# Final norm of two tiles written to another arena, the next tile's loads issued in turn with the stores

**Trace summary.** How to read it: one execution, slowest core, us unless ns; L and a number is a source line. 1 busy time by engine, 2 the same in 40 slices (tenths; PEclk the granted TensorE clock), 3 DMA queues, 4 the chain that set the end, 5 groups by cost and what they waited for, 6 DMA issues and landing times.

```text
span 2285.5 us, 38718 instructions; the slowest of 8 cores (2272.4 to 2285.5 us)
## 1 busy us (share of the span) xinstructions
PE 2026.1 (89%) x12058; PEld 972.2 (43%) x12058; DVE 1170.2 (51%) x2770; ACT 758.6 (33%) x1480; POOL 214.6 (9%) x401
## 2 busy tenths in 40 slices
PE   5887998889988898959999879999899999898997
PEld 2433444334333344424334334444455554444554
DVE  3675455544465435436564644555455554555323
ACT  2323233331335225323333413333223432453111
POOL 1001011010122201111111111000000000000000
PEclk9997999999999999979999879999999999999998
DMA  9987788699776879874566565453433234232333
GB/s 195 215 182 147 212 212 201 163 231 190 219 212 191 224 199 210 191 202 162 189 207 186 175 207 194 164 164 127 146 111 98 94 118 112 91 100 63 115 131 107
DMA packets 128391, 380.27 MB, mean 166 GB/s; under 512 B 19744, under 2 KB 23968, under 8 KB 128160
## 3 DMA queue, kind: packets, MB, share of 16 engines
q1 hardware_dynamic: 84592, 248.80, 34.2%
q0 software_dynamic: 43600, 129.00, 26.6%
HBM read 332.78 MB, written 104.60 MB: 191 GB/s over the span
## 4 chain that ended last, share of the span: by engine, by line
PE 67%; DVE 15%; issue 7%; ACT 5%; DMA 4%; SPq 1%; DVEq 1%; POOL 0%; ACTq 0%; POOLq 0%
PE pb L529 65%; ACT arL L541 3%; DVE arL L554 2%; PE pb L535 2%; DVE arL L563 2%; DVE hT L554 2%; DVE stat L554 1%; DVE stat L806 1%; DVE Sst L554 1%; DMA xT<-xTp 1%; DVE arL L551 1%; DVE stat L557 1%; DMA arG<-st_in 1%; DVE arG L554 1%; SPq L572 1%
## 5 line engine op out<-in xcount | busy, mean ns | idle before, releaser
L529 PE MATMUL pb<-hT,wf 128*128 128x512 bf16 x2816 | 660.8, 385 | 22.5 <-DVE arF L554 4.5
L529 PEld LDWEIGHTS pb<-hT,wf 128*128 128x128 bf16 x2816 | 269.3, 99 | 348.7 <-issue 67.7
L529 PE MATMUL pb<-arF,wf 128*128 128x512 bf16 x1408 | 323.7, 381 | 7.3 <-ACT arL L541 2.3
L529 PE MATMUL pb<-wl,hT 128*128 128x512 bf16 (+1 forms) x1152 | 250.6, 370 | 7.5 <-DVE Sst L554 4.1
L541 ACT ACTIVATE arL<-pb 128x512 bf16<-128x512 f32 (+2 forms) x262 | 188.8, 733 | 190.6 <-PE pb L529 145.6
L551 DVE TENSOR_TENSOR xT<-pb,xT 128x512 f32<-128x512 f32 x160 | 109.4, 689 | 215.1 <-PE pb L529 214.8
L554 DVE SCALAR_TENSOR_TENSOR arF<-arF,pb 128x512 f32<-128x512 f32 (+1 forms) x176 | 120.5, 686 | 181.7 <-ACT arF L541 120.5
L541 ACT ACTIVATE arF<-pb 128x512 f32<-128x512 f32 (+1 forms) x192 | 114.7, 600 | 268.5 <-PE pb L529 263.8
L529 PEld LDWEIGHTS pb<-arF,wf 128*128 128x128 bf16 x1408 | 134.4, 98 | 161.9 <-issue 15.2
L529 PE MATMUL pb<-hT,wl 128*128 128x512 bf16 x800 | 197.4, 393 | 3.4 <-DVE arL L554 1.6
L529 PE MATMUL pb<-arL,wl 128*128 128x512 bf16 (+1 forms) x832 | 193.4, 385 | 2.1 <-ACT arL L541 2.1
(11 more groups left out here) (98 smaller groups left out, 1969.9 us busy)
## 6 DMA issues: line engine op xcount, KB each, us to landing
wl<-wbd SPq DMA_DIRECT2D x123, 512.0 KB, 4.8
wf<-wbd SPq DMA_DIRECT2D x120, 512.0 KB, 4.4
wf<-wbd SPq DMA_DIRECT2D x96, 352.0 KB, 3.3
arG<-st_in POOLq DMA_DIRECT2D x128, 256.0 KB, 4.9
srs<-arG POOLq DMA_DIRECT2D x128, 256.0 KB, 3.5
wl<-wt POOLq DMA_DIRECT2D x41, 512.0 KB, 11.1
wbd<-wl SPq DMA_DIRECT2D x41, 512.0 KB, 14.3
wf<-wt POOLq DMA_DIRECT2D x40, 512.0 KB, 8.9
```

Of the source, the lines that this page charges most:

```text
L529: S.op("pe", lambda e: e.matmul(out, lhsT, rhs, start=start, stop=stop), r, w, d)
```

**Old kernel.**

| | before |
|---|---|
| median of 3 runs | 2289.22 us (2285.49 to 2292.04) |
| the profiled execution: time, span of its slowest core | 2286.51 us, 2285.5 us |
| spans of the eight cores | 2272.4 to 2285.5 us |
| TensorE (matmul) busy | 2026.1 us, 89% |
| VectorE, ScalarE, GpSimd busy | 1170.2, 758.6, 214.6 us |
| mean rate of the DMA | 166 GB/s over the span |
| chain that ended last | TensorE 67%, VectorE 15%, issue 7%, ScalarE 5%, DMA 4% |

**Task.**

```python
for layer in range(DEPTH):
    hp = rms_norm(xp, norm_mix[layer])
    ...                                   # mixer: yp
    xp = xp + yp
    xp = xp + swiglu(rms_norm(xp, norm_ffn[layer]), ffn_w1[layer], ffn_w3[layer], ffn_w2[layer])
y_prompt = rms_norm(xp, norm_final)
```

**Modification.** For all tiles the final norm writes chunks 0 to 6 of y to the feed-forward arena, which is reset for it, and chunk 7 to x as before. For tiles 0 and 1 the stores of y are issued by GpSimd instead of SyncE, on a semaphore of their own, and behind each store GpSimd issues the load of the same chunk of tile t+2. `swap` loads nothing any more and has one step less. Tiles 2 and 3 store from SyncE as before.

```diff
             def load_x(t):
+                for kc in range(KC):
+                    load_xc(t, kc)
+
+            def load_xc(t, kc):
                 cx = pcx[t % 2]
-                for kc in range(KC):
-                    dma("sp" if t < 2 else "pool", cx.xT[:, kc, :], xin_p[kc][:, t * TT:(t + 1) * TT], [], [cx.xb[kc]], f"x{t}{kc}")
+                dma("sp" if t < 2 else "pool", cx.xT[:, kc, :], xin_p[kc][:, t * TT:(t + 1) * TT], [], [cx.xb[kc]], f"x{t}{kc}")
...
-            def norm(cx, gi, P, to_x=False, after=None):
+            def norm(cx, gi, P, to_x=False, after=None, outs=None):
...
-                    stt(dst[:, kc, :NT], cx.xT[:, kc, :NT], gain(gi, kc), b2[:, :NT], ALU.mult, ALU.mult,
-                        [cx.xb[kc], bb2, spb], [db[kc]])
+                    dv, dvb = (dst[:, kc, :NT], db[kc]) if outs is None else outs(kc)
+                    stt(dv, cx.xT[:, kc, :NT], gain(gi, kc), b2[:, :NT], ALU.mult, ALU.mult,
+                        [cx.xb[kc], bb2, spb], [dvb])
...
             def fin(t, P):
                 cx = pcx[t % 2]
+                ys = []
+
+                def outs(kc):
+                    if not ys:
+                        AF_.reset()
+                        for _ in range(KC - 1):
+                            ys.append((AF_.alloc("y", [128, TT], F32), AF_.buf("y")))
+                        ys.append((cx.xT[:, KC - 1, :], cx.xb[KC - 1]))
+                    return ys[kc]
 
                 def after(kc):
-                    dma("sp", yout_p[kc][:, t * TT:(t + 1) * TT], cx.xT[:, kc, :], [cx.xb[kc]], [], "yout")
-                return norm(cx, 4, P, to_x=True, after=after)
+                    dma("pool" if t < 2 else "sp", yout_p[kc][:, t * TT:(t + 1) * TT], ys[kc][0], [ys[kc][1]], [], "youtp" if t < 2 else "yout")
+                    if t < 2:
+                        load_xc(t + 2, kc)
+                return norm(cx, 4, P, to_x=True, after=after, outs=outs)
...
             def swap(t, P):
-                load_x(t)
-                yield
                 yield from norm(pcx[t % 2], 0, P)
...
-                if name in ("yout", "srp", "ko") or name.startswith("sn") or name.startswith("b"):
+                if name in ("yout", "youtp", "srp", "ko") or name.startswith("sn") or name.startswith("b"):
```

**Estimate beforehand.** TensorE is busy for 89% of the span but waits for data where the change acts. Gains of 4 to 6 us (tile 2) and 3 to 5 (tile 3), together about 9, reordering 5 either way: 2280 us, 2267 to 2293 eight times in ten.

**After the run.** Run time went up by 1.3%.

The kernel became slower: 2321.38 us median against 2290.63 us for the kernel before in the same comparison, ratio 1.0129 with a 95% interval of 1.0108 to 1.0149. (Executions in which one die ran disturbed are left out of every ratio here, but not of the medians; without them these two are 2318.40 and 2289.22 us.) The profiled execution's slowest core, core 7, spans 2317.4 us; the slowest before, core 3, spanned 2285.5 us. On core 7 in both, the span is 2317.4 us against 2282.2 us and TensorE is busy for 2032.1 us against 2019.9 us, so about two thirds of the extra time is waiting, and the rest is longer busy time at a mean granted clock of 0.945 against 0.952.

The account below looks back on a forecast made before the run.

Parts of the forecast that it names:

- everything else: Whole kernel: bytes, matmuls and the last two tiles' stores stay nearly the same; stream ordering shifts, 5 us either way.
- The gain at the passage from tile 0 to tile 2: At tile 2: earlier last chunk, and the other chunks' squares already done, take 4 to 6 us off the path.
- the load of chunk 7 waited for all eight stores: Chunk 7 still leaves from x; GpSimd issues sixteen transfers at about 0.53 us each, some 9 us.
- the last chunk, forecast 3 to 5 us earlier: Last x chunk loaded for the next tile: lands 3 to 5 us earlier, as loads of seven chunks overlap stores.
- the forecast of 3 to 5 us: At tile 3's first norm: the early loads take 3 to 5 us off the path.
- The other side: Strongest way to a slower kernel: last chunk no earlier, weights late, reordering costs; about 2297 us; slower had 0.12.
- the new order of the streams: Greedy ordering of the two streams shifts: 5 us either way; in the slower case the reordering costs.
- Sharing: Stores and loads share full DMA engines and one GpSimd queue: last chunk no earlier, weights late; part of 2297 us.
- Shares of 88% to 97%: DMA engines 94%, 88% and 97% busy in the waiting stretches, so overlap gains less than a store's 6.5 us landing.

**Why the prediction was wrong.**

The forecast was 2280 us, faster by 0.4%; the kernel took 2321.38 us, slower by 1.3%.

**The main cause: two waits that nobody wrote.** After the change each multiply of the final norm of tiles 1 and 3 that writes the arena waits for the store just issued. On core 7, the slowest, this made tile 1's eight multiplies 29.4 us long instead of 5.35, and tile 3's 20.0 instead of 5.36. So the passage from tile 1 to tile 3 (from the first of these multiplies to the matmuls that spread the new tile's norm) took 45.7 us instead of 32.7, and the kernel's end, from tile 3's first multiply on, 28.6 us instead of 13.6. In the mean of the eight cores the two are 11.3 and 14.7 us longer, and the spans 27 us. With a semaphore for each tile's stores, and the order of all instructions kept, the kernel took 2291.59 us, 0.9989 of the kernel before (0.9961 to 1.0017). With tile 3's stores alone on their own semaphore it took 2311.74 us: the end was mended, tile 1 was not.

The waits made tile 1's multiplies 24.0 us longer but the passage only 13.0 us. The chains of core 7 show where the other 11 us went: before, all eight loads came behind the last store (6.04 us from its issue to its landing, and 11.11 us for the load that decided); after, seven loads had gone out between the multiplies, and behind the last multiply only chunk 7's store (3.70 us) and load (4.23 us) were left.

**Which step failed.** The prediction said that everything else, the stores of the last two tiles among it, stays nearly the same, and put no wait at the multiplies. It counted what the arena frees (x, for early loads) and not what the arena brings: a record of who read it last. For tile 0 that record holds only feed-forward work, so the first final norm runs without a wait. From then on it holds the store semaphore, and since the kernel's wait on a DMA semaphore is for all counted on it so far, an old store is waited for by way of the newest. The rule stood in the description of the kernel before, and GpSimd's 40.30 us of waiting for a store ahead of its first load showed such a wait; it was applied to chunk 7's load and not to the multiplies. The Trainium skill, in DMA: Bandwidth & Descriptors, section "Why a DMA increments its semaphore by 16 and not by 1", says why a scheduler may not wait for less than the whole count, and advises: "One semaphore per in-flight slot, not one per stream." It gives stale data as the reason; here the same sharing cost time, 29.8 us between the two medians.

**The gain at the passage from tile 0 to tile 2, forecast at 4 to 6 us, was 0.7 us in the mean of the eight cores** (1.1 us on core 7; from 4.7 us shorter to 3.1 us longer). The step was mis-sized. No false wait acts there, and the loads did start early. But the load of chunk 7 waited for all eight stores, as forecast, and the last of these took 13.39 us from issue to landing on core 7, where the last store before had taken 7.97 (11.43 to 14.25 against 5.65 to 8.40 over the eight cores). So the last chunk, forecast 3 to 5 us earlier, landed 25.5 us after the first multiply on core 7, and 25.7 us before the change. With all of y in the arena, so that no load waits for a store, the passage was 27.7 us in the mean of the cores, against 29.8 us with that wait (both with a semaphore for each tile's stores); the kernel took 2286.47 us, 0.9969 of the kernel before (0.9938 to 1.0000). With the eight loads then also issued ahead of the eight stores the passage was 20.4 us, and the kernel took 2272.45 us, 0.9930 of the kernel before (0.9899 to 0.9961). So it is the order of stores and loads in the one queue, more than the wait of chunk 7's load, that kept the gain away. At the passage to tile 3, without the false wait, the cores were 0.4 to 6.5 us faster than before, 3.1 us in the mean: the forecast of 3 to 5 us was near, for a kernel that the change did not make.

**The other side, as forecast, was 2297 us**, by shared DMA engines, the one queue and the new order of the streams. Sharing was real, but it only ate the gain. The order cost nothing that can be measured: with that same order and single-tile semaphores the kernel was level with the kernel before. So the loss came by a way that was not on the list.

**What the DMA's busy share did not say.** Shares of 88% to 97%, at 232 to 302 GB/s, were read as a wire with little left to give. The share does not fix the rate: two stretches of 5 us that follow each other, of the kernel before on core 7 during the stores of tile 0 (busy PE, PEld, DVE, ACT, GpSimd, then clock, DMA share, GB/s), read

```profile
1001.42:1006.42 5.00, 0.00 (x0) 0.00 (x0) 2.34 (x4) 0.00 (x0) 0.00 (x0) 0.92 1.03 352
1006.42:1011.42 5.00, 0.00 (x0) 0.00 (x0) 0.00 (x0) 0.00 (x0) 0.00 (x0) 0.50 1.01 244
```

and over 12 us with early loads and stores overlapping core 7 moved 323 GB/s at a share of 0.93 after the change, and 350 at 1.01 with a semaphore for each tile's stores.

**What to carry to other kernels.**

When a buffer moves into storage that is used in turn, ask which semaphore its last reader counts on, and whether the next user's wait is for that transfer or for all that the semaphore has counted; give each turn its own semaphore. When loads sit on the path and stores do not, issue the loads first: with the bytes unchanged this was worth 14 us between the medians (2286.47 and 2272.45 us) and 7 to 8 us in each of the two passages, more than the early start itself (0 and 3 us). If a group of short instructions that used to be one row of the timeline splits into many with the same releaser in brackets, the cause is named there.

**What the runs showed of the hardware.**

How soon a load issued by GpSimd lands depends on what was issued ahead of it: eight loads interleaved with eight stores took 13.8 us from issue to landing (median, core 7, tile 2), and 5.7 us when issued first; on the other seven cores the medians were 10.5 to 14.8 us and 6.9 to 9.8 us. The Trainium skill, in DMA: Bandwidth & Descriptors, section "Queues, rings and completion order", says, where it describes the queues of SyncE and ScalarE, that each DMA engine consumes descriptors in the order of its ring. These rows are of GpSimd's queue, and they agree.

The granted clock followed the waiting. Over the 50 us from the first multiply of tile 1's final norm on, core 7 (busy times of PE, PEld, DVE, ACT and GpSimd, then clock, DMA share and GB/s), before the change:

```profile
1321.20:1371.20 50.00, 39.35 (x183) 16.69 (x183) 20.36 (x39) 9.94 (x18) 10.69 (x20) 0.81 0.70 223
```

after it:

```profile
1325.80:1375.80 50.00, 32.08 (x135) 12.90 (x136) 14.48 (x29) 9.13 (x16) 11.86 (x22) 0.69 0.51 159
```

and with a semaphore for each tile's stores, all of y in the arena and the loads issued first:

```profile
1306.50:1356.50 50.00, 48.23 (x256) 20.85 (x257) 28.33 (x52) 15.52 (x29) 18.72 (x35) 0.90 0.82 268
```

TensorE ran 135 matmuls in these 50 us after the change, 183 before and 256 with the loads first, and the clock stood at 0.69, 0.81 and 0.90 of 2.4 GHz.
